# First norm weight folded into the input weights; third tile and key weights split ahead of the fourth tile

## The edit

The norm weight is no longer spread over all partitions and multiplied into the tokens. It is loaded as `g1c`, one value a partition and slice, and multiplied into the weights: as the scale of ScalarE's activation for the high halves, as the scalar of VectorE's operation for the low ones, and ahead of the split for the low rank weights. The units k, q, u and g are now split in eight pieces of 256 columns instead of four of 512. The tiles are scaled by `tensor_scalar` with the inverse root alone. The lists of the three engines for the first block are ordered anew: the third tile and the key weights are split before the fourth tile is taken up; the turns of the fourth and fifth tile stand behind the first key group, that of the sixth in the middle of the second, that of the seventh behind it.

```diff
@@ -224,7 +224,8 @@
     ssq = sb("ssq", [P, TT], ctx=c1)
     rstd = sb("rstd", [P, 2 * TT], ctx=c1)
     warm = sb("warm", [P, 1], ctx=c1)
-    g1b = sb("g1b", [P, D], ctx=c1)
+    g1c = sb("g1c", [P, KC], ctx=c1)
+    T2odd = sb("T2", [P, D], ctx=c1)
     wlr = scratch[:, 7808:8064].rearrange("p (k c) -> p k c", k=KC)
     wlr_both = low[:, 2560:3072].rearrange("p (k c) -> p k c", k=KC)
     wlr_hi, wlr_lo = wlr_both[:, :, 0:SB], wlr_both[:, :, SB:2 * SB]
@@ -238,7 +239,7 @@
 
     T1s = [T1even[:, :, :, :], lr_or_decay[:, 0:768].rearrange("p (w a t) -> p w a t", w=3, a=2)]
 
-    T2s = [t.rearrange("p (a i t) -> p a i t", a=2, i=4) for t in (xn[:, 1, :], g1b[:, :])]
+    T2s = [t.rearrange("p (a i t) -> p a i t", a=2, i=4) for t in (xn[:, 1, :], T2odd[:, :])]
     Pm = scratch[:, 8320:8832].rearrange("p (h t) -> p h t", h=HEADS)
     khN = scratch[:, 8832:9088].rearrange("p (a d) -> p a d", a=2)
     o2 = scratch[:, 7296:7808]
@@ -403,8 +404,9 @@
                          ).then_inc(s_w[s // 2048], 16)
 
         load_x(0)
-        sp.dma_start(g1b[:], A["norm1_g"].broadcast_to([P, D])).then_inc(s_g1, 16)
         load_x(1)
+        with nc.allow_non_contiguous_dma(reason="a vector, one value a partition"):
+            sp.dma_start(g1c[:], A["norm1_g"].rearrange("l (k p) -> p (l k)", p=P)).then_inc(s_g1, 16)
         load_x(2)
         sp.wait_ge(s_pad, 2)
         sp.dma_start(wlr[:, :, 0:LR], w_in[:, :, C_L:C_L + LR]).then_inc(s_wlr, 16)
@@ -459,7 +461,7 @@
                                             xn[0:r, i % 2, (4 * h + k) * P:(4 * h + k + 1) * P], ident[0:r, 0:r])
                 t.then_inc(s_tr, 1)
 
-        def group(kind, m, b):
+        def group(kind, m, b, midway=None):
             n = index[(kind, m, b)]
             if n >= 3:
                 s, c = out_sem(n - 3)
@@ -494,6 +496,8 @@
                 out = acc(n)[:, 0:BLK[b][1]]
                 hi, lo = tokens(b)
                 for k in range(KC):
+                    if midway is not None and k == 4:
+                        turn(midway)
                     if b == 0 and k % 2 == 0:
                         pe.wait_ge(s_wl, piece[unit_of(kind, m)] + k // 2 + 1)
                     whi, wlo = weights(kind, m, k)
@@ -505,19 +509,24 @@
         pe.wait_ge(s_gc, GC)
         for i in range(3):
             turn(i)
-        for b in range(3):
-            if b < 2:
-                turn(3 * b + 3)
-            pe.wait_ge(s_tl, 6 * b + 6)
-            if b == 0:
-                pe.wait_ge(s_lrl, 1)
-            group("lr", 0, b)
-            if b < 2:
-                turn(3 * b + 4)
-            group("k", 0, b)
-            if b < 2:
-                turn(3 * b + 5)
-            group("k", 1, b)
+        pe.wait_ge(s_tl, 6)
+        pe.wait_ge(s_lrl, 2)
+        group("lr", 0, 0)
+        group("k", 0, 0)
+        turn(3)
+        turn(4)
+        group("k", 1, 0, midway=5)
+        turn(6)
+        pe.wait_ge(s_tl, 12)
+        group("lr", 0, 1)
+        turn(7)
+        group("k", 0, 1)
+        turn(8)
+        group("k", 1, 1)
+        pe.wait_ge(s_tl, 18)
+        group("lr", 0, 2)
+        group("k", 0, 2)
+        group("k", 1, 2)
         pe.wait_ge(s_const, 16 * 7)
         for m in range(PG):
             t = nc.tensor.transpose(bank[0][:, m * P:m * P + DEC_B * HIST], hist[:, m * P:(m + 1) * P],
@@ -669,9 +678,12 @@
             at = slot(kind, m)
             j, c = LOADED[unit_of(kind, m)]
             act.wait_ge(s_w[j], c)
-            for j in range(4):
-                nc.scalar.copy(ring_r[:, at + 2048 + j * 512:at + 2048 + (j + 1) * 512],
-                               raw[:, at + j * 512:at + (j + 1) * 512]).then_inc(s_wh, 1)
+            act.wait_ge(s_g1, 16)
+            for k in range(KC):
+                x = nc.scalar.activation(ring_r[:, at + 2048 + k * 256:at + 2048 + (k + 1) * 256],
+                                         raw[:, at + k * 256:at + (k + 1) * 256], ACT.Copy, scale=g1c[:, k:k + 1])
+                if k % 2:
+                    x.then_inc(s_wh, 1)
 
         def evac(kind, m, b):
             n = index[(kind, m, b)]
@@ -701,21 +713,30 @@
         act.wait_ge(s_gc, GC)
 
         nc.scalar.activation(warm[:], eps_c[:], ACT.Sqrt)
-        for i in range(TT):
-            square(i)
-            if i >= 1:
-                tokens_hi(i - 1)
-            if i == 2:
-                act.wait_ge(s_wlr, 16)
-                nc.scalar.copy(wlr_hi, wlr).then_inc(s_lrh, 1)
-            elif i == 3:
-                weights_hi("k", 0)
-            elif i == 5:
-                evac("lr", 0, 0)
-                evac("k", 0, 0)
-            elif i == 6:
-                evac("k", 1, 0)
-        tokens_hi(TT - 1)
+        square(0)
+        square(1)
+        tokens_hi(0)
+        act.wait_ge(s_lrl, 1)
+        nc.scalar.copy(wlr_hi, wlr).then_inc(s_lrh, 1)
+        square(2)
+        tokens_hi(1)
+        tokens_hi(2)
+        weights_hi("k", 0)
+        square(3)
+        square(4)
+        evac("lr", 0, 0)
+        square(5)
+        tokens_hi(3)
+        evac("k", 0, 0)
+        tokens_hi(4)
+        square(6)
+        tokens_hi(5)
+        evac("k", 1, 0)
+        square(7)
+        tokens_hi(6)
+        square(8)
+        tokens_hi(7)
+        tokens_hi(8)
         weights_hi("q", 0)
         for b in (1, 2):
             for kind, m in (("lr", 0), ("k", 0), ("k", 1)):
@@ -739,7 +760,8 @@
         for k in range(KC):
             if k % 4 == 0:
                 act.wait_ge(s_w[k // 4], 32 if k == 0 else 16)
-            nc.scalar.copy(weights("v", 0, k)[0], raw[:, k * 512:(k + 1) * 512]).then_inc(s_wh, 1)
+            nc.scalar.activation(weights("v", 0, k)[0], raw[:, k * 512:(k + 1) * 512], ACT.Copy, scale=g1c[:, k:k + 1]
+                                 ).then_inc(s_wh, 1)
         evac("q", 1, 1)
         evac("q", 0, 2)
         evac("q", 1, 2)
@@ -879,30 +901,40 @@
 
         def weights_lo(kind, m):
             at, p0 = slot(kind, m), piece[unit_of(kind, m)]
-            for j in range(4):
-                dve.wait_ge(s_wh, p0 + j + 1)
-                nc.vector.tensor_tensor(ring_r[:, at + j * 512:at + (j + 1) * 512], raw[:, at + j * 512:at + (j + 1) * 512],
-                                        ring_r[:, at + 2048 + j * 512:at + 2048 + (j + 1) * 512].bitcast(F32),
-                                        ALU.subtract).then_inc(s_wl, 1)
-
-        for i in range(TT):
+            for k in range(KC):
+                dve.wait_ge(s_wh, p0 + k // 2 + 1)
+                x = nc.vector.scalar_tensor_tensor(
+                    out=ring_r[:, at + k * 256:at + (k + 1) * 256], in0=raw[:, at + k * 256:at + (k + 1) * 256],
+                    scalar=g1c[:, k:k + 1], in1=ring_r[:, at + 2048 + k * 256:at + 2048 + (k + 1) * 256].bitcast(F32),
+                    op0=ALU.mult, op1=ALU.subtract)
+                if k % 2:
+                    x.then_inc(s_wl, 1)
+
+        def scaled(i):
             r = ROWS[i]
             dve.wait_ge(s_rt, i + 1)
             link(nc.vector.reciprocal(rstd[0:r, i:i + 1], rstd[0:r, TT + i:TT + i + 1]))
-            if i == 0:
-                dve.wait_ge(s_g1, 16)
             if i >= 2:
                 dve.wait_ge(s_tr, 2 * (i - 1))
-            nc.vector.scalar_tensor_tensor(out=xn[0:r, i % 2, :], in0=x_in[i][0:r, :],
-                                           scalar=rstd[0:r, i:i + 1], in1=g1b[0:r, :], op0=ALU.mult,
-                                           op1=ALU.mult).then_inc(s_xn, 1)
-            if i >= 1:
-                tokens_lo(i - 1)
-            if i == 2:
-                dve.wait_ge(s_lrh, 1)
-                nc.vector.tensor_tensor(wlr_lo, wlr, wlr_hi.bitcast(F32), ALU.subtract).then_inc(s_lrl, 1)
-            elif i == 3:
-                weights_lo("k", 0)
+            nc.vector.tensor_scalar(xn[0:r, i % 2, :], x_in[i][0:r, :], rstd[0:r, i:i + 1], None, ALU.mult).then_inc(s_xn, 1)
+
+        scaled(0)
+        scaled(1)
+        dve.wait_ge(s_g1, 16)
+        dve.wait_ge(s_wlr, 16)
+        nc.vector.tensor_tensor(wlr, wlr, g1c[:].unsqueeze(2).broadcast_to([P, KC, SB]), ALU.mult).then_inc(s_lrl, 1)
+        tokens_lo(0)
+        scaled(2)
+        tokens_lo(1)
+        dve.wait_ge(s_lrh, 1)
+        nc.vector.tensor_tensor(wlr_lo, wlr, wlr_hi.bitcast(F32), ALU.subtract).then_inc(s_lrl, 1)
+        tokens_lo(2)
+        weights_lo("k", 0)
+        for i in range(3, TT):
+            scaled(i)
+            if i >= 5:
+                tokens_lo(i - 2)
+        tokens_lo(TT - 2)
         tokens_lo(TT - 1)
         dve.wait_ge(s_const, 16 * 7)
 
@@ -1082,8 +1114,8 @@
         for k in range(KC):
             whi, wlo = weights("v", 0, k)
             dve.wait_ge(s_wh, piece["v"] + k + 1)
-            nc.vector.tensor_tensor(wlo, raw[:, k * 512:(k + 1) * 512], whi.bitcast(F32),
-                                    ALU.subtract).then_inc(s_wl, 1)
+            nc.vector.scalar_tensor_tensor(out=wlo, in0=raw[:, k * 512:(k + 1) * 512], scalar=g1c[:, k:k + 1],
```

(1 more changed line is left out.)

## The program it belongs to

```python
# x_prompt (1, 1024, 1024), x_sample (8, 8, 1024), everything float32
def rmsnorm(x, g):
    y = x * lax.rsqrt(jnp.mean(x * x, axis=-1, keepdims=True) + EPS)
    return y * g

def trunk_layer(x, ...):
    h = rmsnorm(x, norm1_g)
    proj = h @ w_in                       # (1024 + 64 tokens) x 1024 @ 1024 x 2064
    u, q, k, v, g, gk_lr = split(proj)    # widths 512, 256, 256, 512, 512, 16
    a = pool_mixer(u, ...)
    b = gla_mixer(q, k, v, g, gk_lr, ...)
    x = x + concat(a, b) @ w_out
    x = x + hier_moe(rmsnorm(x, norm2_g), ...)
    ...
```

## Where the time went without the edit

| what | value |
|---|---|
| time, median of 3 runs | 885.43 us (884.93 to 885.59) |
| the profiled execution, time | 889.36 us |
| its span (first to last instruction) | 887.5 us |
| TensorE matmul busy | 848.3 us (96%) |
| VectorE busy | 525.4 us (59%) |
| ScalarE busy | 376.3 us (42%) |
| mean share of full clock granted to TensorE | 0.971 |

### Its profile

The page is one execution under the profiler, slowest core; times in us unless marked ns, Lnnn a source line. Parts: engine busy times, 40 slices in busy tenths (PEclk is TensorE's granted clock), DMA queues, the critical chain, the costliest instruction groups (busy, mean ns, idle before and its releaser), DMA issues.

```text
span 887.5 us, 15695 instructions
## 1 busy us (share of the span) xinstructions
PE 848.3 (96%) x5784; PEld 751.4 (85%) x5784; DVE 525.4 (59%) x1211; ACT 376.3 (42%) x710; POOL 249.9 (28%) x272
## 2 busy tenths in 40 slices
PE   4999999999999999999599999999999999999993
PEld 3999879999988787776499999998999999999992
DVE  6527423656778435556575666655666666666573
ACT  7445303545367425543334443353433543434542
POOL 1000000000000110001036555455545565455562
PEclk9999999999999899997599999999999999999997
DMA  9220001102223182335168889887898888899872
GB/s 299 54 96 25 24 1 48 48 1 55 48 96 96 55 275 95 144 143 213 61 218 307 291 304 352 275 300 242 306 333 280 313 301 283 310 324 314 290 252 59
DMA packets 117610, 167.08 MB, mean 188 GB/s; under 512 B 15989, under 2 KB 94905, under 8 KB 117574
## 3 DMA queue, kind: packets, MB, share of 16 engines
q1 hardware_dynamic: 102213, 136.00, 45.5%
q0 software_dynamic: 15360, 30.59, 10.0%
HBM read 147.36 MB, written 41.17 MB: 212 GB/s over the span
## 4 chain that ended last, share of the span: by engine, by line
PE 30%; POOL 7%; issue 7%; DMA 5%; DVE 2%; ACT 0%; POOLq 0%; DVEq 0%
PE bank L1869 19%; DMA out<-ot,lists_now 3%; PE bank L1879 2%; POOL hold_at L1788 2%; PE bank L1890 2%; PE bank L1881 2%; PE bank L1880 2%; POOL out L1772 2%; POOL big L1759 1%; PE bank L1857 1%; POOL sums L1772 1%; DMA big<-h_rows,lists 1%; DMA old<-sums,lists_next 1%; PE bank L1850 0%; DVE big L2008 0%
## 5 line engine op out<-in xcount | busy, mean ns | idle before, releaser
L1869 PE MATMUL bank<-big,ring 128*128 128x160 f32 x2048 | 287.6, 302 | 1.4 <-DVE x L2185 1.3
L1869 PEld LDWEIGHTS bank<-big,ring 128*128 128x128 f32 x2048 | 283.4, 192 | 2.9 <-DVE x L2185 1.4
L1788 POOL TENSOR_TENSOR hold_at<-ident 128x1 f32<-128x1 f32 x63 | 52.8, 838 | 169.9 <-DVE lists L2041 125.0
L2112 DVE TENSOR_TENSOR wdlo<-wdn,split 128x1024 fp32r<-128x1024 f32 x64 | 76.6, 1217 | 0.0
L1966 ACT ACTIVATE sg<-bank 128x160 f32<-128x160 f32 x64 | 19.5, 304 | 108.4 <-PE bank L1869 108.2
L1970 ACT CAST split<-wdn 128x1024 fp32r<-128x1024 f32 x64 | 64.9, 1039 | 0.0
L500 PE MATMUL bank<-split,ring_r 128*128 128x384 f32 (+1 forms) x192 | 64.4, 336 | 0.1
L502 PE MATMUL bank<-split,ring_r 128*128 128x384 f32 (+1 forms) x192 | 61.7, 321 | 0.0
L2107 DVE TENSOR_TENSOR hs<-hid,hs 128x128 fp32r<-128x128 f32 x64 | 18.7, 293 | 56.7 <-ACT hs L1972 56.3
L1879 PE MATMUL bank<-split,hs 128*128 128x512 f32 x128 | 52.1, 407 | 0.0
L1371 PE MATMUL bank<-split,ring_r 128*128 128x512 f32 (+1 forms) x128 | 51.7, 404 | 0.3 <-PEq L1171 0.3
(11 more groups left out here) (387 smaller groups left out, 1822.7 us busy)
## 6 DMA issues: line engine op xcount, KB each, us to landing
wdn<-in_w_down SPq DMA_DIRECT2D x32, 1024.0 KB, 9.6
ring<-in_w_gate SPq DMA_DIRECT2D x32, 1024.0 KB, 6.0
ring<-in_w_up SPq DMA_DIRECT2D x32, 1024.0 KB, 9.4
ring<-in_w_in SPq DMA_DIRECT2D x8, 1024.0 KB, 5.5
x<-in_x_prompt SPq DMA_DIRECT2D x8, 512.0 KB, 5.2
h_rows<-h SPq DMA_DIRECT2D x8, 512.0 KB, 2.7
sums<-x SPq DMA_DIRECT2D x8, 512.0 KB, 3.7
v<-in_x_prompt SPq DMA_DIRECT2D x4, 512.0 KB, 6.8
```

The costliest lines, as they stand in the source:

```text
L1788: nc.gpsimd.tensor_tensor(hold_at[:], ident[:, 0:1], ident[:, 1:2], ALU.add).then_inc(e_hold, 1)
L1869: x = nc.tensor.matmul(bank[f % 2][:, side * 256:side * 256 + W], ring[:, u, k, c0:c0 + P], xT[:, k, :], start=k == 0, stop=k == KC - 1)
L2112: nc.vector.tensor_tensor(wdlo[:, k, :], wdn[:, k // 2, (k % 2) * D:(k % 2 + 1) * D], wdhi[:, k, :].bitcast(F32), ALU.subtract).then_inc(e ...
```

## Timing with the edit

The edit cost 0.7% of the run time.

| | kernel before | changed kernel |
|---|---|---|
| median of the runs made beside each other | 883.34 us (17 runs, 876.76 to 889.87) | 887.61 us (17 runs, 886.40 to 890.41) |
| ratio | | 1.007, 95% interval 1.0047 to 1.0092 |
| profiled execution, time and span | 889.36, 887.5 us | 886.41, 884.7 us |
| TensorE matmul busy | 848.3 us (96%) | 844.6 us (95%) |
| VectorE, ScalarE busy | 525.4, 376.3 us | 526.3, 383.7 us |

The changed kernel is slower, though its one profiled execution happens to be shorter than that of the kernel before. The reason for that is in the experts, far from the change: between 600 and 640 us the profiled execution of the kernel before had TensorE busy for 38.34 us at 0.96 of the clock, the changed one for all 40.00 us at full clock.

The account below looks back on a forecast made before the run. TensorE, with hardly a gap after its first products, was taken as the bound. A net gain of about 1 us against 3.3 us from the gap gave 2.3 us slower, plus 0.3 us for the clock: 888.0 us, range 885.8 to 891.0.

Parts of the forecast that it names:

- The earlier start: At the first products: they wait for the third tile alone and start near 16.9 us instead of 19.12, 2.2 us sooner.
- strongest rival: At the start: second tile over 1 us sooner, products near 14.5 us, gap only 2.5 us, total 883.5 us; faster: chance 0.1.
- The turns given back: Among the first block's products: the fourth tile's turn, formerly done ahead of them, now falls among them, about 0.8 us back.
- the slow clock: In the first block: part of the key products may run at the first low rank group's slow rate, costing 0.4 us.
- The gap: At the second block: products wait for the sixth tile's low half until 4.3 us after the key group; TensorE stands 3.5 us.
- The fall of the clock at the gap: Behind the gap: if the clock falls, the next group runs slowly and adds 2 us; held possible, put in with 0.3 us.
- the folding itself costs time in later stages: Rival from a follow-up run, behind the start: small pieces and other transfers make folding 2 us or more slower; no chance given.

## Afterwards

### Why the prediction was right in its direction and left out half of the loss

The main cause of the measured loss is the gap that the new order opens in TensorE at the second token block. TensorE stands still for 3.25 us, waiting for the sixth tile's low half, which VectorE makes only after scaling the eighth tile; that scaling needs squares which ScalarE takes only after copying out the last key group. With that low half made ahead of the scaling (and the seventh tile's ahead of the next one), and nothing else altered, the changed kernel took 876.8 us instead of 887.6 to 888.8 and was slightly faster than the kernel before (ratio 0.996, 0.9926 to 0.9994). With the gap alone put into the kernel before, that kernel took 890.4 us (ratio 1.0072, 1.0045 to 1.0099). These differences are larger than the gap itself, because with the gap nearly all executions are of the slower of two kinds that the kernel before has; more on them below.

Point by point:

- **The earlier start was seen, and undersized.** Forecast was 2.2 us, measured 3.9: the products began at 15.23 us instead of 19.12 (in the second trace of the changed kernel at 15.88, 3.2 us sooner). The term was taken with the third turn where it had been, at 13.65 us. But without the 512 KB of the spread norm weight ahead of it the second tile came sooner, the two first turns ran back to back, and the third turn began at 12.51. That was the way to a faster kernel that the prediction named as its strongest rival; it came true at the start, but left a gap of 3.25 us and not of 2.5. In the first trace the third turn also ran at the raised clock, 1.09 us instead of 1.97. Scaling a tile took 0.75 us instead of 1.28. The Trainium skill (VectorE: DVE Perf Modes, "The perf-mode tier table") has float32 `tensor_scalar` in SBUF at twice the plain rate. The trace agrees that it is the faster form: 0.75 against 1.28 us for a tile, a factor of 1.7.
- **The turns given back and the slow clock were seen and sized right.** 3.9 us at the first product had shrunk to 2.6 us at the end of the first block (31.46 against 34.05 us): 1.3 us given back, where 1.2 was forecast. The slow clock's part fell on the low rank group and not on the key products: it was 5.2 us from the group's start to the next, where it had been 4.8.
- **The gap was seen and sized right.** Forecast was a start of the second block 4.3 us after the key group's end and a standstill of 3.5 us; measured 4.3 and 3.25. Together with the larger gain at the start the second block began only 0.9 us late, where the sum gave 2.5.
- **The fall of the clock at the gap was put in as possible.** In one trace of the changed kernel the group behind the gap ran at full rate (2.99 us), in the other the clock fell 0.8 us into it (4.56 us). Forecast was 2 us when it falls; the group was 1.6 us longer.
- **The large step that was missing is in routing, 370 us after the change.** The kernel before has two kinds of execution, by whether TensorE's granted clock falls to half (1.2 of 2.4 GHz) right behind the last tile's router, at 412.5 us, or only at 420.8 us. Ahead of the fall at 412.5 TensorE had worked with short waits, 0.7, 0.5 and 0.3 us. In one kind 24 matmuls that stand ahead of the tokens' ranks take 10.49 us, in the other 5.45, and the experts begin at 440.3 or 433.5 us. The kinds have medians of 885.2 and 878.5 us and means of 885.2 and 879.0; 26 of 64 runs of the kernel before were of the short kind and none of the 29 of the changed kernel. By 26/64 times the 6.2 us between the means this is worth 2.5 us on average, almost half of the 5.5 us between all runs (mean 882.7 us over those 64, 888.2 over the 29 of the changed kernel). The other 3.0 us are the changed kernel's loss against the long kind. Up to the first product of the experts it is 1.5 us in the trace whose clock holds at the gap and 3.1 in the one whose clock falls. What a wait of 1.3 us among the experts adds (2.6 us in the second of these traces, 4.2 in the profiled execution of the kernel before) has not been tied to the change.
- **That lateness alone, without a gap, can take the short kind away was tested.** With busy matmuls of 2.4 us added to the kernel before, one of 12 executions was short; with 1.2 us, eight of 12. The last tile's turn, behind which the routing stands, then began 2.3 and 1.0 us later than before. In the two traces of the changed kernel it began 1.0 us later where the clock held at the gap and 2.6 us where it fell. So lateness may explain the executions of the second sort, but not those of the first, which are no later than the kernel that kept eight of 12. The Trainium skill (TensorE: Matmul & The Clock Gate, "What's actually happening") says that the watch on TensorE's activity runs free and doesn't start with the kernel, so that the moment of a change differs from run to run; the two traces of the one kernel, with the first rise at 23.4 and at 21.5 us, agree.

So the time fell in the range, 887.6 us for a forecast of 888.0, partly by luck. Two errors cancelled: the start gained 1.0 to 1.7 us more than forecast, and the loss in routing was not in the sum at all. And the forecast was a loss of 2.6 us on 885.43 us, the median of three runs that were all as long as the long kind; over 17 runs the kernel before has 883.34 us, and the loss measured is 4.3 us. Of the rivals, that the folding itself costs time in later stages fell: the folding in the old order took 882.5 us against 883.2 (ratio 0.998, 0.9947 to 1.0014) and was ahead by 2.1 us at the second block.

That the gap is what removes the short kind is shown by taking it out (seven of 12 short) and by putting it in (one of 12). By which way it does so is open: a delay by 1.2 us leaves the short kind common and one by 2.4 us nearly removes it, while the changed kernel, where its clock holds at the gap, is later by only 1.0 us at the last tile and still has none.

### What to carry to other kernels

When a list is ordered anew, follow for each block the last half that its first product needs, through every engine's list: one low half behind one scaling of a later tile cost 3.25 us of the busiest engine and ate the 2.6 us that the new start had won. Where runs of one kernel spread by 1% on one core, look at the mean granted clock of each run and compare runs of the same clock first. Then ask whether the change moved a thin stretch of TensorE, however far behind it: added work of 1.2 us left the time as it was, and 2.4 us cost 4 us.

### What the runs showed of the hardware that was not expected

- The clock fell to half where TensorE was not idle. In the long execution of the kernel before it had been busy for 1.27 us of the 2.52 us from 410.0 us to the fall, with no wait above 0.7 us, and then it stayed at half for 30.7 us, through a stretch (420 to 430 us) with 8.09 us of slow work. It fell at 289.6 us too, for 6.8 us, while TensorE ran 32 matmuls of 16 columns one behind another from 286.7 us on. A listed busy share of 1.00 was no sign here that the clock would stay up.
- At a gap of 3.25 us, and at one of 3.79, the clock was still full when TensorE took up its work again. It fell 0.8 and 0.9 us later, while the next group was running, and in another execution of the changed kernel it did not fall there at all.
- Two executions of the same kernel began their experts 6.8 us apart (433.5 and 440.3 us), though up to the last tile's turn they were only 0.8 us apart (409.6 and 410.4 us), the first rise of the clock having come 1.9 us sooner in the shorter one.
- Transposes of a turn took 1.09 us at the raised clock and 1.97 us at the low one, and in the changed kernel the clock could rise early, at 10.3 us, on the two turns that ran back to back, only to be at half again from 13.7 to 20.5 us, when the first products needed it.
